# Computing a conditioning projection on the vector engine beside the MLPs instead of on the matrix engine in gaps

### What is the reference?

```
x = first_block(x, mem, ...)            # 2 layers, width 1024, 256 tokens
for i in range(4):                      # second block: 256 latent + 256 context tokens
    mod_l = silu(c) @ w_mod[i] + b_mod[i]        # one row, [1024] x [1024, 6144]
    mod_c = silu(c_ctx) @ w_mod[i] + b_mod[i]    # a second row, same weights
    sh1, sc1, gt1, sh2, sc2, gt2 = split(mod, 6)
    h = rms_norm(x) * (1 + sc1) + sh1
    x = x + gt1 * mixer_i(h)            # i = 0: GLA, 1: convolution, 2: attention, 3: GLA
    h = rms_norm(x) * (1 + sc2) + sh2
    x = x + gt2 * (square(relu(h @ w_in[i])) @ w_out[i])     # the MLP, 1024 -> 4096 -> 1024
```

### What was edited?

The modulation of layer 0 (48 steps) stays on TensorE. Its `fill` calls in the attentions and beside the MLPs are gone; in the delta-rule layer `fill` may do two steps instead of one at each place. The modulation of layers 1 to 3 moves to VectorE: beside the MLP of the layer before, slabs 0 to 7 of every ten have a step each. A step takes 128 rows of `w_mod` by 1024 columns (512 KB, as before) and does two instructions of 1024 columns, one per sample: the first row block `acc = w * c`, the other seven `acc = w * c + acc`, with `c` a value per partition. After slab 9 of each ten TensorE sums the 128 partitions of both accumulators with four matmuls of 512 columns against a constant that has a one in a single column (`pick`). Three such sums go to different rows of one bank; after slabs 29 and 59 ScalarE copies the bank's 512 columns, after slabs 31 and 61 TensorE turns them with four transposes, and VectorE adds the bias with three small instructions.

```diff
-        self.beside = {s for s, (p, _, _, _) in self.slab.items()
-                       if p.name in ("w_mlp_in", "w_mlp_out") and p.index < LAYERS2 - 1 and s % 2 == 0}
+        self.beside = self.modulation_beside()
...
-MOD_GROUPS = [(layer, g) for layer in range(LAYERS2) for g in range(6 * D // BG_N)]
+MOD_GROUPS = [(0, g) for g in range(6 * D // BG_N)]
...
+            for at, s in enumerate(slabs):
+                due = beside[s] = {}
+                which, step = divmod(at, 10)
+                if which < 6 and step < KD:
+                    due["step"] = ((layer - 1) * 6 + which) * KD + step
+                if which < 6 and step == KD + 1:
+                    due["sum"] = (layer - 1) * 6 + which
+                for third in range(2):
+                    batch, summed = (layer - 1) * 2 + third, 30 * third + 29
+                    due |= {summed: dict(rows=batch), summed + 2: dict(turn=batch), summed + 3: dict(add=batch)}.get(at, {})
```

TensorE's program:

```diff
+    def modulation_beside(due):
+        if "turn" in due:
+            b = due["turn"]
+            pe.wait_ge(*k.mod_act.at(("batch", b)))
+            bank = take(("batch", b))
+            for j in range(4):
+                ins = nc.tensor.transpose(bank[:, j * P:(j + 1) * P], k.modrow_all[:, j * P:(j + 1) * P], k.ident)
+            ins.then_inc(*k.mod_sum.up(("turned batch", b)))
+        if "sum" in due:
+            g = due["sum"]
+            r = g % BATCH
+            if r == 0:
+                pe.wait_ge(*k.mod_act.at(("batch", g // BATCH - 1) if g else ("rows", len(MOD_GROUPS) - 1)))
+            pe.wait_ge(*k.mod_dve.at(("step", KD * g + KD - 1)))
+            for part in range(4):
+                half, sample = divmod(part, 2)
+                ins = nc.tensor.matmul(k.mod_bank[32 * part:32 * part + 32, :], k.con("pick", 32 - r, 32),
+                                       k.mod_acc[:, sample, half * 512:(half + 1) * 512], start=(r == 0),
+                                       stop=(r == BATCH - 1))
+            ins.then_inc(*k.mod_sum.up(("sum", g)))
...
+            if "step" in k.beside.get(s, ()):
+                k.order.append(("mod", FIRST_ROW + k.beside[s]["step"]))
             if s in k.beside:
-                fill(1, ("slab", s))
+                modulation_beside(k.beside[s])
...
-            if i % a.every == 0:
-                fill(1, (tag, i))
...
-            fill(1, ("delta", n))
+            fill(2, ("delta", n))
...
-                fill(1, ("delta", n, li))
+                fill(2, ("delta", n, li))
```

VectorE's program (ScalarE's has the copy of the bank at its place):

```diff
+        if "step" in due:
+            i = due["step"]
+            g, kk = divmod(i, KD)
+            slot = (FIRST_ROW + i) % NBG
+            dve.wait_ge(*k.bg_in[slot].at(FIRST_ROW + i))
+            if kk:
+                dve.wait_ge(*k.mod_dve.at(("step", i - 1)))
+            elif g:
+                dve.wait_ge(*k.mod_sum.at(("sum", g - 1)))
+            w = k.bg[slot].rearrange("p k n -> p (k n)")
+            for sample in range(2):
+                acc, c = k.mod_acc[:, sample, :], k.silu_c[:, kk, sample:sample + 1]
+                if kk:
+                    ins = nc.vector.scalar_tensor_tensor(out=acc, in0=w, scalar=c, in1=acc, op0=ALU.mult, op1=ALU.add)
+                else:
+                    ins = nc.vector.tensor_scalar(acc, w, c, None, ALU.mult)
+            ins.then_inc(*k.mod_dve.up(("step", i)))
...
             cut_lo(s + LEAD)
             if s - 1 in k.beside:
-                mod_add(("slab", s - 1))
+                modulation_beside(k.beside[s - 1])
...
-            if i % a.every == 0:
-                mod_add((tag, i))
```

More of the change, by code:

```diff
@@ L485, in begin, with modulation_beside @@
         self.mod_known, self.mod_at = self.mod_at, {}
+    def modulation_beside(self):
+        beside = {}
+        for layer in range(1, LAYERS2):
+            slabs = sorted(s for s, (p, _, _, _) in self.slab.items()
+                           if p.name in ("w_mlp_in", "w_mlp_out") and p.index == layer - 1)
+            for at, s in enumerate(slabs):
[8 more added lines that the diff above has]
+                    due |= {summed: dict(rows=batch), summed + 2: dict(turn=batch), summed + 3: dict(add=batch)}.get(at, {})
+        return beside
     def slab_of(self, flat, s):
@@ L1100, in mod_rows, with modulation_beside @@
             copied[0] += 1
+    def modulation_beside(due):
+        if "rows" in due:
+            b = due["rows"]
+            act.wait_ge(*k.mod_sum.at(("sum", BATCH * b + BATCH - 1)))
+            act.wait_ge(*k.mod_sum.at(("turned batch", b - 1) if b else ("turned", len(MOD_GROUPS) - 1)))
+            nc.scalar.activation(k.modrow_all, k.mod_bank, ACT.Copy).then_inc(*k.mod_act.up(("batch", b)))
     def begin_product(name):
@@ L1755, in mod_add, with modulation_beside @@
             added[0] += 1
+    def modulation_beside(due):
+        if "add" in due:
+            b = due["add"]
+            dve.wait_ge(*k.mod_sum.at(("turned batch", b)))
+            bank = k.banks.of(("batch", b)).rearrange("p (n h s r) -> p h n s r", n=4, h=2, s=2)
+            for r in range(BATCH):
+                layer, which = divmod(6 + BATCH * b + r, 6)
+                bias = k.vec("b_mod", (layer * 6 + which) * KD, KD).rearrange("p (h n) -> p h n", h=2)
+                out = k.mod_v[:, layer, which * KD:(which + 1) * KD, :].rearrange("p (h n) s -> p h n s", h=2)
+                ins = nc.vector.tensor_tensor(out, bank[:, :, :, :, r], bias.unsqueeze(3).to_broadcast([P, 2, 4, 2]),
+                                              ALU.add)
+            ins.then_inc(*k.mod_dve.up(("batch", b)))
+            k.banks.give(("batch", b), k.mod_dve.now())
+        if "step" in due:
[15 more added lines that the diff above has]
+            ins.then_inc(*k.mod_dve.up(("step", i)))
     def begin_product(name):
```

31 lines of the change are left out of this document (21 added, 10 removed).

### What does the profiler show before the change?

One profiled execution on the slowest core, in us unless ns is written; L12 is line 12 of the kernel. 1 busy time (PEld: TensorE's weight loads), 2 busy tenths in 40 slices (PEclk: granted clock), 3 DMA queues, 4 the chain that ended last, 5 costly groups with the idle time before them and its releaser, 6 DMA issues. The chain is left out here.

```text
span 3502.7 us, 45916 instructions
## 1 busy us (share of the span) xinstructions
PE 3187.5 (91%) x19092; PEld 2586.3 (74%) x19092; DVE 1855.9 (53%) x3108; ACT 1480.5 (42%) x2404; POOL 0.2 (0%) x4
## 2 busy tenths in 40 slices
PE   7899987699997998999998799999988999978899
PEld 5789976588995666777774367777746788855799
DVE  5648766355865655423357743343464434366655
ACT  5446555154655443313243533232464323253544
POOL 0000000000000000000000000000000000000000
PEclk9999989999998999999999899999999999989899
DMA  6565553256553213444431134444243233231365
GB/s 218 169 206 168 178 159 113 73 175 198 175 168 110 65 61 97 128 137 132 133 96 36 54 114 135 130 134 131 76 145 115 90 96 97 78 95 37 118 184 156
DMA packets 281727, 436.19 MB, mean 125 GB/s; under 512 B 14672, under 2 KB 125520, under 8 KB 281520
## 3 DMA queue, kind: packets, MB, share of 16 engines
q1 hardware_dynamic: 278912, 428.80, 39.6%
q10 hardware_dynamic: 2608, 4.46, 0.4%
HBM read 432.16 MB, written 1.05 MB: 124 GB/s over the span
## 5 line engine op out<-in xcount | busy, mean ns | idle before, releaser
L1736 DVE TENSOR_TENSOR wlo_t<-raw_t,whi_t 128x1024 fp32r<-128x1024 f32 (+2 forms) x640 | 753.0, 1187 | 1190.7 <-ACT whi_t L1086 1190.2
L1086 ACT ACTIVATE whi_t<-raw_t 128x1024 fp32r<-128x1024 f32 (+2 forms) x640 | 652.3, 1027 | 1235.8 <-PE bank L661 1170.9
L659 PE MATMUL bank<-xn_hi,whi_t 128*128 128x256 f32 (+1 forms) x2720 | 923.9, 340 | 85.4 <-DVE wlo_t L1736 29.8
L661 PE MATMUL bank<-xn_hi,wlo_t 128*128 128x256 f32 (+1 forms) x2720 | 904.8, 333 | 0.0
L660 PE MATMUL bank<-xn_lo,whi_t 128*128 128x256 f32 (+1 forms) x2720 | 904.7, 333 | 0.0
L659 PEld LDWEIGHTS bank<-xn_hi,whi_t 128*128 128x128 f32 x2720 | 524.7, 193 | 174.7 <-issue 61.9
L660 PEld LDWEIGHTS bank<-xn_lo,whi_t 128*128 128x128 f32 x2720 | 525.3, 193 | 48.5 <-issue 2.2
L661 PEld LDWEIGHTS bank<-xn_hi,wlo_t 128*128 128x128 f32 x2720 | 524.3, 193 | 49.2
L659 PE MATMUL bank<-mlp_hi,whi_t 128*128 128x512 f32 (+1 forms) x1024 | 375.4, 367 | 0.0
L661 PE MATMUL bank<-mlp_hi,wlo_t 128*128 128x512 f32 (+1 forms) x1024 | 371.5, 363 | 0.0
L660 PE MATMUL bank<-mlp_lo,whi_t 128*128 128x512 f32 (+1 forms) x1024 | 371.4, 363 | 0.0
(11 more groups left out here) (407 smaller groups left out, 4181.6 us busy)
## 6 DMA issues: line engine op xcount, KB each, us to landing
bg_t<-in_w_mod SPq DMA_DIRECT2D x192, 512.0 KB, 3.8
raw_t<-in_w_mlp_in SPq DMA_DIRECT2D x128, 512.0 KB, 3.7
raw_t<-in_w_mlp_out SPq DMA_DIRECT2D x128, 512.0 KB, 4.2
raw_t<-in_ffn_w_up SPq DMA_DIRECT2D x80, 512.0 KB, 4.4
raw_t<-in_gla_w_in SPq DMA_DIRECT2D x48, 512.0 KB, 3.8
raw_t<-in_ffn_w_down SPq DMA_DIRECT2D x44, 512.0 KB, 4.7
raw_t<-in_xattn_wkv SPq DMA_DIRECT2D x32, 512.0 KB, 4.5
raw_t<-in_od_w_in SPq DMA_DIRECT2D x24, 512.0 KB, 3.9
```

Of the source, the lines that this page charges most:

```text
L659: nc.tensor.matmul(out, hi[:, kk - k0, col], x_hi, start=start, stop=False)
L661: ins = nc.tensor.matmul(out, lo[:, kk - k0, col], x_hi, start=False, stop=stop)
L1086: nc.scalar.activation(k.pair[s % NPAIR][0][:, 0:size], k.raw[s % NRAW][:, 0:size], ACT.Copy).then_inc(*k.w_hi.up(s))
L1736: nc.vector.tensor_tensor(lo, k.raw[s % NRAW][:, 0:size], hi.bitcast(F32), ALU.subtract).then_inc(*k.w_lo.up(s))
```

### How fast was the old version?

| | |
|---|---|
| median of 3 runs | 3500.36 us (3499.62 to 3500.65) |
| the profiled execution, its own time | 3504.32 us |
| its span in the profile | 3502.7 us |
| mean granted clock of TensorE, share of full speed | 0.959 |
| TensorE's matmuls busy | 3187.5 us, 91% |
| VectorE busy | 1855.9 us, 53% |
| ScalarE busy | 1480.5 us, 42% |
| loads of `w_mod` | 192 of 512 KB |

### What was predicted before the run?

TensorE was taken as the bound, matmuls busy 91% of the span. Terms 33 + 6 + 12 + 2 + 3.5 - 1 = 55.5 us off 3504.3 gave 3448.8, at the median 3444.9; said 3444, range 3425 to 3470.

### Did it help?

The edit saved 1.9% of the run time.

The kernel before ran in 3500.5 us (median of 4 runs, 3499.6 to 3507.3), the changed kernel in 3438.5 us (4 runs, 3433.8 to 3442.2). The ratio is 0.981, 95% interval 0.980 to 0.983. The forecast was 3444, the range 3425 to 3470. The profiled execution took 3435.1 us with a span of 3433.6, which is 69.1 us less than the span before; the sum of the prediction was 55.5. The total is nearly right for the median, but the account behind it has larger errors that partly cancel, and they are the subject of what follows.

A forecast was written before the change was run, and what follows sets the result against it.

The forecast's parts named there:

- MLPs: Three MLPs of layers 0 to 2: steps leave TensorE, sums and transposes come, 1146.3 to 1113.0 us, 33 us gained.
- Rival D: In the MLPs, the sums' four matmuls don't share the array: 42 us more, 3486 us; chance 0.04.
- VectorE's waits: Beside the MLPs, waits for VectorE cost nothing; if the cover is gone, three sums wait 1 us each.
- The limit of 4.0 us a step: Beside the MLPs, each VectorE step could take 4.0 us instead of 2.5 before VectorE became the bound.
- worst-case chain: At slab 7 of an MLP, VectorE's queued work ends the step at 9.9 us, sum due at 10.9: 1 us left.
- Grouped attention: VectorE's maxima and ScalarE set the pace; 18 pairs of small additions leaving give 4.9 us, in all 6 us.
- Rival C: TensorE feeds the attention loops earlier; the grouped attention gives back all 27 us instead of 6: 3423 us; chance 0.12.
- B: Rival: TensorE's work in the attentions was hidden, only the MLPs and the convolution gain: 3464 us; chance 0.14.
- Memory attentions: Both together gain 12 us: in each, 4.7 from waits for scores and 1.3 from additions and five last steps.
- Convolution: VectorE's 24.34 us wait goes but TensorE ends last; three removed fills and small additions give 3.5 us.
- rival E: TensorE falls to 1.2 GHz in the attentions, 48 us replace the gain of 20: 3512 us; chance 0.04.
- A: Rival: the whole kernel gains as summed, within its smaller bounds, 3432 to 3458 us; chance 0.62.

The follow-up runs named there:

- Run 7: Changed kernel with each sum's four matmuls done twice, the extra four with a selector of zeros: 3456.0 us, ratio 0.986.
- run 8: Changed kernel with a third VectorE instruction of 1024 columns, times zero, in each modulation step (3.9 us a step): 3496.7 us, ratio 0.997.
- run 9: Changed kernel with a third VectorE instruction of 512 columns, times zero, in each modulation step (3.3 us a step): 3459.7 us, ratio 0.987.
- Run 6: Changed kernel with VectorE's two small modulation instructions put back at every second place in the attentions, plus a new 640-byte tile: 3454.4 us, ratio 0.986.
- run 5: Changed kernel with TensorE's step matmuls put back in the four attentions, on constants, without turns, copies, additions or loads: 3456.9 us, ratio 0.987.
- run 11: Changed kernel run and profiled once more, with no edit, as the measure for other runs on its chip: 3438.5 us, ratio 0.981.
- run 3: Kernel before, without the fill of two steps behind the third MLP's modulation of layer 2's attention norm: 3499.5 us, ratio 0.999.
- run 4: Kernel before, with the modulation addition between VectorE's depthwise channels done one place later: 3504.3 us, ratio 1.000.
- run 1: Changed kernel with two full matmuls on existing data filling TensorE's gap behind each of its first two depthwise channels: 3435.9 us, ratio 0.980.
- run 2: Changed kernel with ScalarE making each next depthwise channel's first four diagonals before waiting for the channel ahead (early diagonals): 3430.8 us, ratio 0.979.
- run 12: On top of run 2, thrown-away matmuls on constants while TensorE waits in the norms of the second block: 3412.1 us, ratio 0.973.
- run 10: Changed kernel with one unused tile of 640 bytes a partition ahead of the scratch tiles, no instruction changed: 3443.4 us, ratio 0.982.

### Why was the prediction right or wrong?

**MLPs (33 forecast, 35.3 measured): right.** The accumulating instruction took 1.279 us against 1.28 from the columns of the earlier trace rows. The plain scaling took 0.75 and not as long as the others, so that VectorE was 103 to 106 us busier in an MLP instead of about 115. A sum took 1.20 against 1.15; a batch, at 0.44 against 0.75, was oversized. The DMA share came to 0.50 in the first two MLPs, as forecast. Run 7 shows what the estimate leaned on: the four matmuls overlap. Rival D is out. The page on TensorE of the Trainium skill (TensorE: Matmul & The Clock Gate, "Part 3: Packing small matmuls — row/col tiling") says that matmuls in different tiles of the array run concurrently; the trace agrees, with 0.85 us for four.

**VectorE's waits (three sums, up to 1 us each): right where it mattered.** They waited three times, 1.3 us in all. The limit of 4.0 us a step was wrong. It was worked out from the average (which also has a slip: 391.4 us over 64 slabs is 6.1 us, not 5.7), and runs 8 and 9 lose 23.1 us at 3.3 us a step and 62.6 at 3.9. The worst-case chain of the prediction, which left 1 us at the sum of slab 7, was the better guide: in run 9 the last step alone adds 0.8 us, and what earlier steps leave behind would come on top.

**Grouped attention (6, measured 6.6): right, and most of it from where the prediction had it.** It took 4.9 from VectorE's additions at 0.27 us a pair. Run 6 puts them back and loses 4.4 to 5.3; run 5 puts TensorE's steps back and loses 1.6, which is under the stretch's spread. Rival C, that all 27 us of TensorE's work would come back, is out, and so is B.

**Memory attentions (12, measured 21.4): the mechanism was right, the term mis-sized.** It was the 4.7 us that I took from the waits for scores: 6.8 less the first wait. Run 5 brings exactly that wait back, 6.9 us in 8 times, and yet the stretch grows by 9.1 us. The full price, 13 x 0.7 = 9.1, was the right term; the prediction had 6 for everything, with the five last steps and the additions at 1.3. The row counts only what VectorE waits at the maxima, at 8 units; an account that would fit is that the other five steps, ahead of the first unit and behind the last, lie in TensorE's path too, where no wait for scores shows them, but no run separates them. What remains, 21.4 - 18.2 = 3.2 us for both stretches, may belong to the turns, the copies and the additions; with the second profile of the changed kernel (run 11: 107.7 + 106.5) it is 1.6, and the second memory attention of before also took 118.1 and 115.6 us in runs 3 and 4, so the remainder is within the spread.

**Convolution (3.5, measured -0.2): wrong.** That TensorE ends last and VectorE's 24 us wait buys nothing was right; run 4 lets VectorE end its channels 11 us earlier and the stretch doesn't move. The 3.1 us of removed fills did go (0.9 + 0.9 + 1.3 by the starts of the rows), and 0.2 of the 0.4 behind them. The step that failed is the clock: I had looked for its fall in the attentions only. With the fills between channels gone TensorE has nothing to do for 2.03 us there, and both following channels took 1.7 us more, 3.4 in all. Runs 1 and 2 show it. It is rival E's mechanism in a place where the rival didn't look. Where it did look, in the attentions, the clock did not hold as the prediction expected: it fell to 0.83 in the causal and 0.96 in the grouped attention, and the prediction's sign "clock above 0.95 in the attentions" failed in the causal one. What that cost isn't separated, since no run raises the clock there alone. With TensorE's steps back (run 5) it rose to 0.90 and 1.00 and the stretches took 0.4 us less and 1.6 more; in runs 1, 2 and 12 it was 0.78 to 0.79 in the causal attention, and that stretch took 1.8 us more. The Trainium skill (TensorE: Matmul & The Clock Gate, "Why this matters for your kernels") warns of idle gaps between bursts of matmuls. The trace agrees that a gap costs clock, but the gap here, 2.03 us, is shorter than those it warns of; the measurement decides.

**The qkv product of layer 2 (0 forecast, 6.9 measured): missed.** The prediction asked what each removed step costs TensorE, not what its turn holds. The wait of 3.97 us with the name of the modulation's addition as its releaser stood in the trace of before, in a stretch that I had not opened. Run 3 takes the two steps away alone and the stretch has its 36.1 us.

**Delta-rule layer (+1, measured 0.0):** the second step per place fits, as forecast. **Feed-forward parts and the product ahead of the delta-rule layer (+3.1):** not forecast, and not clear of the spread: the first feed-forward part took 206.3, 203.3 and 205.8 us in before and runs 3 and 4, the second 204.9, 205.1 and 201.3 in the changed kernel, its second profile and run 1, though none of these kernels differ there.

The misses cancel in part: +9.4 and +6.9 against -3.7 and -3.1, and +4.1 from the small differences of the other terms, so that the span gained 69.1 us instead of 55.5. That the median came within 5.5 us of the forecast is in part luck: the convolution, taken too high, and the qkv stretch, taken at nothing, have nothing to do with one another, and some 7 us of the span's gain don't show in the medians. The chances have a slip as well: A, B, C and D add up to 0.92, not 0.94, and C's 3423 lies just outside the range that is said to hold most of it.

### What carries over to other kernels?

Filler work on the matrix engine has two hidden sides: it keeps the granted clock up and its results hold buffers. When it is removed, look at each gap that it filled and at each bank that it took; thrown-away matmuls on constants in the waits brought 14.7 us of span here, on top of what the early diagonals brought. Price work on an engine that has other work queued ahead and behind at its full time, and work on the engine that only answers at the waits it causes. An average share says little of how much an engine can take when its results are due at fixed places: count the slack at the due place. And profile the same kernel twice before explaining a stage difference of 2 or 3 us: here stretches that no edit touched differed by as much.

### What did the runs show of the hardware?

- TensorE waited for 2.03 us between two dense runs of matmuls and the next 26.88 us of work took 28.57, with the granted clock at 0.50 in a slice of 2 us that begins 2.07 us behind the start. With 1.88 us of matmuls in the gap, and 0.32 us of waiting, it took 26.88; so it did before the change, with a step's work and 1.76 us of waiting.
- In a stretch with many short waits (the delta-rule layer) the clock differed between executions of the same instructions, 1.00 against 0.91 in one 20 us piece, and the layer took 136.3 or 142.1 us.
- Moving tiles by 640 bytes a partition changed the mean distance of 512-column product matmuls from 0.2280 to 0.2308 us with the granted clock at 0.98 to 0.99 in both: 13.5 us over three MLPs (runs 10 and 11; run 6 shows the same).
- Four fp32 matmuls of 512 columns with 32 stationary columns each, in four different quarters of the array's columns, cost 0.85 us together when four more were added (run 7).
